# Wider column tiles in the modulation sums on TensorE, and odd attention heads drained after the weight split on VectorE

## The diff under test

It has two parts. In `pe_mods` the 128 columns of each of the four blocks are summed in two tiles of 64 columns instead of four of 32. In `dve_mixer` the first step of an odd head moves from the start of the slot to the place that even heads already have, behind the second step of head `h - 2`, the recurrence steps and the split of a slab.

```diff
--- before.py
+++ after.py
@@ -725,8 +725,8 @@
                 u = take(ring, "mod", pmod[0])
                 pe.wait_ge(*(yield from st.taken.of(i)))
                 for j in range(4):
-                    for r in range(0, 128, 32):
-                        t = pe.matmul(u.t[r:r + 32, j:j + 1], acc[:, j * 128 + r:j * 128 + r + 32], one[:, 0:1],
+                    for r in (0, 64):
+                        t = pe.matmul(u.t[r:r + 64, j:j + 1], acc[:, j * 128 + r:j * 128 + r + 64], one[:, 0:1],
                                       start=True, stop=True, skip_group_check=True)
                 t.then_inc(u.fill(), 1)
                 pmod[0] += 1
@@ -2190,15 +2190,13 @@
             for t, (kind, j, col) in enumerate(zjob):
                 h = t - HEAD0
                 yield from dve_mods(t - 1)
-                if 0 <= h < 16 and h % 2:
-                    yield from dve_head(h, 0)
                 if 0 <= h - 2 < 16:
                     yield from dve_head(h - 2, 1)
                 for jj in range(4):
                     if 2 <= t - RNN[jj] < 6:
                         yield from dve_rnn(jj, t - RNN[jj])
                 yield from dve_lo(st, t + NP)
-                if 0 <= h < 16 and h % 2 == 0:
+                if 0 <= h < 16:
                     yield from dve_head(h, 0)
                 if kind == "xr":
                     dve.wait_ge(*(yield from act_step.of("xc", j, 1)))
```

## What the kernel has to compute

```python
c_act = jax.nn.silu(c)
mod = (c_act @ w_mod[l] + b_mod[l])[:, None, :]
shift_m, scale_m, gate_m, shift_f, scale_f, gate_f = jnp.split(mod, 6, axis=-1)
h = rms_norm(x, norm_mix[l]) * (1.0 + scale_m) + shift_m
z = h @ w_in[l]
qa, ka, va, xr, yr, qc, kc, vc, g_logits = jnp.split(z, IN_OFFSETS, axis=-1)
...
s = jnp.einsum('bnqkgd,bnskd->bnkgqs', qb, kb).astype(jnp.float32) * (HEAD_DIM ** -0.5)
...
m = jnp.maximum(jnp.max(s, axis=-1, keepdims=True), sink)
p = jnp.exp(s - m)
```

## Where the time went without the edit

| what | value |
|---|---|
| median of 3 runs | 2057.23 us (2055.63 to 2057.57) |
| profiled execution: its own time / span of the trace | 2057.23 us / 2055.1 us |
| mean granted TensorE clock | 0.990 of full speed |
| busy TensorE (PE) / weight loads (PEld) | 2009.1 us (98%) / 1791.2 us (87%) |
| busy VectorE (DVE) / ScalarE (ACT) / GpSimd (POOL) | 1703.8 us (83%) / 1256.9 us (61%) / 39.5 us (2%) |
| PE share of the chain that ended last | 89% |
| 60 to 460 us, five stretches of 80 us: PE busy | 79.64, 78.88, 79.52, 79.69, 80.00 us |
| the same: DVE busy | 64.42, 62.56, 70.85, 68.46, 72.70 us |
| line 729 (modulation sums): matmul records, load records | 1,248, 1,248 (14.3 to 986.7 us) |
| line 729: min/median/max of one load record | 106/113/157 ns |

### Profiler output for the unedited kernel

How to read it: one execution, slowest core, us unless ns; L and a number is a source line. 1 busy time by engine, 2 the same in 40 slices (tenths; PEclk the granted TensorE clock), 3 DMA queues, 4 the chain that set the end, 5 groups by cost and what they waited for, 6 DMA issues and landing times.

```text
span 2055.1 us, 32745 instructions
## 1 busy us (share of the span) xinstructions
PE 2009.1 (98%) x13665; PEld 1791.2 (87%) x13665; DVE 1703.8 (83%) x1874; ACT 1256.9 (61%) x1269; POOL 39.5 (2%) x77
## 2 busy tenths in 40 slices
PE   7999999999899999999999999999999999999997
PEld 6899999999879899999878888888888888888886
DVE  6787988988786768887479898898888988898987
ACT  3468745654434454443367777777777777777775
POOL 3010000000000000000000000000000000000000
PEclk8999999999999999999999999999999999999999
DMA  9874776768643459999259999999999999999994
GB/s 310 290 249 137 244 248 198 261 224 292 207 161 123 138 170 332 316 316 323 84 204 369 369 342 373 344 372 355 356 358 352 365 352 367 357 348 372 361 370 157
DMA packets 337576, 589.16 MB, mean 287 GB/s; under 512 B 10517, under 2 KB 150315, under 8 KB 337424
## 3 DMA queue, kind: packets, MB, share of 16 engines
q1 hardware_dynamic: 333776, 580.70, 80.7%
q0 software_dynamic: 3008, 5.78, 1.1%
q10 hardware_dynamic: 640, 0.52, 0.1%
HBM read 585.89 MB, written 1.07 MB: 286 GB/s over the span
## 4 chain that ended last, share of the span: by engine, by line
PE 89%; DVE 5%; ACT 2%; issue 2%; DMA 1%; SPq 0%; DVEq 0%; ACTq 0%
PE bk L657 15%; PE bk L659 15%; PE bk L658 15%; PE bk L651 11%; PE bk L653 11%; PE bk L652 11%; DVE wlo L1957 1%; DVE macc L1982 1%; PE bk L1202 1%; ACT whi L1339 1%; DMA raw<-in_w_mod 1%; PE bk L1251 1%; PE bk L713 1%; PE bk L1114 1%; PE bk L715 1%
## 5 line engine op out<-in xcount | busy, mean ns | idle before, releaser
L1957 DVE TENSOR_TENSOR wlo<-raw,whi 128x2048 fp32r<-128x2048 f32 x477 | 1080.9, 2268 | 223.1 <-ACT whi L1339 222.2
L1339 ACT CAST whi<-raw 128x2048 fp32r<-128x2048 f32 x477 | 903.2, 1894 | 389.5 <-PE bk L659 259.0
L651 PE MATMUL bk<-HH,whi 128*128 128x256 f32 x1480 | 425.1, 287 | 0.7 <-DVE KC L2233 0.4
L652 PE MATMUL bk<-HL,whi 128*128 128x256 f32 x1480 | 417.5, 282 | 0.0
L653 PE MATMUL bk<-HH,wlo 128*128 128x256 f32 x1480 | 417.2, 282 | 0.0
L657 PE MATMUL bk<-whi,xh 128*128 128x512 f32 x896 | 354.6, 396 | 0.0
L659 PE MATMUL bk<-wlo,xh 128*128 128x512 f32 x896 | 349.4, 390 | 0.0
L658 PE MATMUL bk<-whi,xl 128*128 128x512 f32 x896 | 348.7, 389 | 0.0
L651 PEld LDWEIGHTS bk<-HH,whi 128*128 128x128 f32 x1480 | 282.4, 191 | 6.4 <-issue 3.8
L652 PEld LDWEIGHTS bk<-HL,whi 128*128 128x128 f32 x1480 | 282.5, 191 | 1.1 <-issue 0.7
L653 PEld LDWEIGHTS bk<-HH,wlo 128*128 128x128 f32 x1480 | 282.4, 191 | 0.0
(11 more groups left out here) (378 smaller groups left out, 2471.5 us busy)
## 6 DMA issues: line engine op xcount, KB each, us to landing
raw<-in_moe_w SPq DMA_DIRECT2D x334, 1024.0 KB, 6.1
raw<-in_ada_w SPq DMA_DIRECT2D x56, 1024.0 KB, 5.5
raw<-in_ff_w SPq DMA_DIRECT2D x40, 1024.0 KB, 5.8
raw<-in_w_in SPq DMA_DIRECT2D x29, 1024.0 KB, 5.4
raw<-in_w_mod SPq DMA_DIRECT2D x24, 1024.0 KB, 5.8
raw<-in_w_up SPq DMA_DIRECT2D x22, 1024.0 KB, 5.2
raw<-in_attn_w_qkv SPq DMA_DIRECT2D x12, 1024.0 KB, 5.5
raw<-in_w_branch SPq DMA_DIRECT2D x8, 1024.0 KB, 4.9
```

The source lines that it names most:

```text
L651: pe.matmul(o, sh, mh, start=start, stop=False, skip_group_check=True)
L652: pe.matmul(o, sh, ml, start=False, stop=False, skip_group_check=True)
L1339: act.copy(whi[k][:, :n], raw[q.slot[i]][:, :n]).then_inc(q.hi_done.mark(g), 1)
L1957: dve.tensor_tensor(wlo[k][:, :n], raw[q.slot[i]][:, :n], whi[k][:, :n].bitcast(F), ALU.subtract).then_inc(q.taken.mark(i), 1)
```

## Timing with the edit

Run time went up by 0.53%.

| | before | after |
|---|---|---|
| median | 2056.37 us (2055.47 to 2057.57, 5 runs) | 2066.38 us (2065.59 to 2069.41, 5 runs) |
| profiled execution: its own time / span | 2057.23 / 2055.1 us | 2065.59 / 2063.5 us |
| TensorE busy / VectorE busy | 2009.1 / 1703.8 us | 2015.8 / 1703.4 us |
| line 729: matmul records / load records | 1,248 / 1,248 | 624 / 624 |

The kernel became slower by 10.0 us: ratio 1.0053, 95% interval 1.0041 to 1.0065. VectorE does the same work; TensorE has half as many matmuls at line 729 and is still busy longer.

The account below looks back on a forecast made before the run. The prediction took TensorE to set the pace in the stage from 60 to 460 us. It summed 2057.2 + 1.5 (wider tiles) + 2.9 (late drain) = 2061.6, rounded to 2061.0 us, range 2053.5 to 2067.0.

Parts of the forecast that it names:

- Wider tiles: Modulation groups at line 729: each changes by -0.05 to +0.15 us, likeliest +0.04 us, thus +1.5 us for 39.
- the array is filled with the same number of columns either way: Modulation groups: halving the matmuls and doubling their width leaves the columns filled unchanged; group estimate likeliest +0.04 us.
- The strongest way to a faster kernel: Modulation groups: if records set the pace, 39 groups save 4.7 us; half the wait made up, 2054.0 us; faster: 0.18.
- One late drain: Odd head's score drain, moved behind the weight split, ends near 206.7 us: TensorE waits about 2.9 us, once.
- the other pairs drain in time: Score drains of the other head pairs: early enough, some barely, so no further wait was counted.
- the earlier splits gain nothing that shows: Weight splits on VectorE coming 0.9 us earlier: no gain, because TensorE hardly waits for them.
- Part is made up: TensorE's late-drain wait of about 2.9 us: some may be made up, so 2061.6 was rounded to 2061.0 us.
- the premise that what is added on TensorE reaches the end: Stage from 60 to 460 us: TensorE is busy nearly throughout, so a nanosecond saved or added there reaches the end.

## Afterwards

### Why the prediction was wrong

The direction was right; the size was not: +3.8 us was forecast (2061.0 us) and +10.0 us measured (2056.37 to 2066.38 us, ratio 1.0053, 1.0041 to 1.0065). The main cause is two losses of about equal size that add up: the wider tiles alone cost 4.9 us (2061.16 beside 2056.31 us), and the odd heads drained behind the split alone cost 5.6 us (2061.87 us); the product of their ratios, 1.0026 x 1.0027, is the 1.0053 of the whole.

1. **Wider tiles, forecast +0.04 us a group and at most +0.15 us: mis-sized.** A group (the row of matmuls that puts 512 sums in place; there are 39) went from 0.36 to 0.56 us. The failed step is the argument that the array is filled with the same number of columns either way, so that a wider tile costs next to nothing. The 512 columns of a group are the same, but it matters how many column groups take them in turn. With 32-column tiles four neighbouring matmuls lie in four column groups and overlap; with 64-column tiles two do: 0.09 us into a group 13 loads of 32 columns had started in the first case and 4 of 64 columns in the second. Holding everything else and putting four matmuls of the same 32 columns in a row made a group 0.80 us long and the kernel 11.7 us slower (2068.02 us); 64-column tiles in such a row took 0.81 us, and full 128-column matmuls 0.90 us. The Trainium skill, "TensorEngine Tiling (Array Packing)", section "Key Properties", states that different tiles can load weights and multiply in parallel; the 0.36 against the 0.80 us agrees for tiles that differ in their columns alone. The forecast had read the pace from the few 64-column loads of the trace before, 0.18 to 0.42 us for eight matmuls. The upper end came true (0.41 us), and against the 0.24 us of before it alone gives 0.17 us more; the forecast allowed 0.15 us and took 0.04 us as likeliest. The last 0.03 us is the longer load record at the end of a group, 138 ns in place of 113 ns, which the sum left out.

2. **The strongest way to a faster kernel, half the records in half the time: wrong.** With 128-column matmuls, 8 records in place of 32, the group took 0.90 us.

3. **One late drain: right; that the order costs nothing else: not quite.** The forecast was a single wait of about 2.9 us, where the odd head, now behind a split of 2.29 us, frees its bank after the next scores want it. The trace shows 3.17 us there. With that one head left in place and all other odd heads moved the time was 2056.66 us beside 2056.31 us (-1.6 to +2.1 us), so it is also right that the other pairs drain in time (but for one wait of 0.2 us), and that the earlier splits gain nothing that shows. But one earlier split has a cost that the forecast put at nothing: near 106 us it now waits 1.00 us for ScalarE's rounding, and a product near 113 us that waited 0.36 us for VectorE waits 1.24 us (1.04 us with both changes).

4. **What the wait brings behind it: missed, the second failed step.** The forecast counted the wait and let part of it be made up. Instead the granted clock was 0.50 (the level of 1.2 GHz of the two, 1.2 and 2.4) behind a wait of 3.17 us in which TensorE ran no matmul, and until past 212 us the matmuls of 256 columns followed at 0.21 us in place of 0.12 us. That cost 2.6 us in the changed kernel and 1.5 us with the moved heads alone. The Trainium skill, "TensorE: Matmul & The Clock Gate", section "HAM oscillation — how this bites in real kernels", tells of waits between bursts of matmuls that bring the lower clock back; the rows agree.

5. **Part is made up: right, but of the other term.** Longer groups of 39 x 0.20 = 7.8 us cost only 4.9 us alone, because TensorE waits elsewhere anyway (at one wait for the squares from VectorE 5.0 us in place of 5.5 us); the premise that what is added on TensorE reaches the end held for that part alone. Of the late drain nothing came back that the times show: in the profiled execution with the moved heads alone TensorE was 1.26 us behind the kernel before just ahead of the wait and 5.99 us behind it some 35 us later, so the wait and the lower clock took 4.7 us, and the medians at the end are 5.6 us apart.

What stays open: whether loading the columns or handing out the sums keeps matmuls of the same columns apart, as no run here separates the two; where all of the 2.9 us that the longer groups do not cost was made up; and whether the 0.9 us longer wait near 113 us reaches the end.

### What to carry to other kernels

Many small matmuls in a row, here with one moving column each, were cheapest where neighbours lay in different column groups of the array, and narrower tiles then beat wider ones although there were more of them; read the length of the whole row of matmuls, up to the start of the next product, and not the duration of one record. Before moving a step behind a longer one on another engine, look for the pair of rows where its buffer is next wanted: here one head of eight made nearly all of the loss. Where TensorE sets the pace, add to the price of a wait of some microseconds what the matmuls behind it lose at the lower clock; here it was half to four fifths of the wait again.

### What the runs showed of the hardware that was not expected

Sixteen two-record matmuls of 32 columns and one moving column took 0.36 us with neighbours in four column groups and 0.80 us with neighbours in the same one, and 128-column matmuls of the same content, a quarter as many, took 0.90 us. The lower clock after a wait of nearly the same length (3.17 and 3.15 us) cost 2.6 us in one execution and 1.5 us in the other.
